# Lower parts of two weight tiles made by GpSimd instead of VectorE during the recurrent mixer's evacuations

## The diff under test

GpSimd makes the first two of the three lower parts: the same subtraction, on the same tiles and slots, followed by the same release of the raw buffer. VectorE signals at the mixer's entry (splits_over) that its earlier splits are done, and GpSimd waits for that once. The two calls in front of the evacuations are gone from VectorE; the third, near the end, stays.

```diff
         def rk_vector(dve, n, l):
             d_ = dve.drain
+            dve.drain().then_inc(f["splits_over"], 1)
             dve.wait_ge(f["in_act"], 14)
...
             for d in range(2):
-                refill_vector(dve, n + d + 1)
                 rk_evacuate_vector(dve, d)
...
+        LAYER_TILES = 6 * FG + IN_TILES + 4
+
+        def rk_pool(pool, n, l):
+            pool.wait_ge(f["splits_over"], 1)
+            pool.drain()
+            n = l * LAYER_TILES + 3 * FG + IN_TILES
+            for d in range(2):
+                m = n + d + SPLIT
+                take(pool, hi_ready[m % RAW])
+                pool.tensor_tensor(wlo[:, m % SPLIT, :], raw[:, m % RAW, :], whi[:, m % SPLIT, :], ALU.subtract) \
+                    .then_inc(split_ready[m % SPLIT], 1)
+                pool.drain().then_inc(raw_free[m % RAW], 1)
...
+        POOL["rwkv"] = rk_pool
```

More of the change, by code:

```diff
@@ L161 @@
          "xt_ready", "pos_in", "angles", "decay_in", "grow_in", "x_out"]
-LAYER_FLAGS = ["in_act", "in_dve", "ret_put", "mla_put", "k_copied", "ret_gated", "rk_vsb", "part_y", "part_added", "rot", "roped", "ret_scores", "ret_decayed", "ret_o", "ret_sq", "ret_ms", "ret_rt", "mla_w", "mla_sq",
+LAYER_FLAGS = ["in_act", "in_dve", "ret_put", "mla_put", "k_copied", "ret_gated", "rk_vsb", "splits_over", "part_y", "part_added", "rot", "roped", "ret_scores", "ret_decayed", "ret_o", "ret_sq", "ret_ms", "ret_rt", "mla_w", "mla_sq",
                "mla_ms", "mla_rt", "mla_normed", "qkv", "qk_copied", "mla_rot", "mla_roped", "mla_scores", "mla_max",
```

## The computation

```python
h = x + 0.5 * ffn(rmsnorm(x, ffn1_norm))        # ffn1
u = rmsnorm(h, mix_norm) @ w_in                 # mix_in: conv, retention, recurrent, attention parts
y = concat(conv(u), rwkv_bidirectional(u), retention(u), mla(u)) @ w_out   # rwkv, out
h = h + y
h = h + 0.5 * ffn(rmsnorm(h, ffn2_norm))        # ffn2
```

## Where the time went without the edit

| | |
|---|---|
| median of three runs | 2761.27 us (2760.13 to 2761.35) |
| the profiled execution: its own time, its span | 2762.98 us, 2761.2 us |
| busy share of the span | TensorE 96%, weight load 82%, VectorE 73%, ScalarE 53%, GpSimd 3% |
| all lower parts from raw buffers (L314) | 394 of them, 902.5 us on VectorE, mean 2291 ns |

### Profiler output for the unedited kernel

One profiled execution on the slowest core, in us unless ns is written; L12 is line 12 of the kernel. 1 busy time (PEld: TensorE's weight loads), 2 busy tenths in 40 slices (PEclk: granted clock), 3 DMA queues, 4 the chain that ended last, 5 costly groups with the idle time before them and its releaser, 6 DMA issues.

```text
span 2761.2 us, 46458 instructions
## 1 busy us (share of the span) xinstructions
PE 2652.7 (96%) x18240; PEld 2264.5 (82%) x18240; DVE 2003.5 (73%) x1862; ACT 1472.2 (53%) x1433; POOL 87.6 (3%) x82
## 2 busy tenths in 40 slices
PE   8999999999999989999999888999999999999998
PEld 7889887888889888888889886787777878787876
DVE  6665876666666956676667755888888878888887
ACT  4444514444444504455446623676666666676766
POOL 6000005000000000000000000000000000000000
PEclk9999999999999999999999998999999999999999
DMA  8564313655563305655564305999999989999993
GB/s 280 193 196 137 111 49 123 197 183 183 184 188 124 112 19 169 195 187 172 188 196 140 123 2 192 348 348 346 322 338 346 345 318 343 347 342 342 335 338 121
DMA packets 343040, 602.00 MB, mean 218 GB/s; under 512 B 12000, under 2 KB 180832, under 8 KB 342752
## 3 DMA queue, kind: packets, MB, share of 16 engines
q1 hardware_dynamic: 335264, 590.85, 63.0%
q10 hardware_dynamic: 7616, 8.85, 1.0%
HBM read 598.61 MB, written 1.05 MB: 217 GB/s over the span
## 4 chain that ended last, share of the span: by engine, by line
PE 54%; DMA 27%; DVE 10%; ACT 4%; DVEq 2%; issue 2%; another core or an unknown queue 1%; ACTq 0%; PEldq 0%; SPq 0%; PEld 0%; POOLq 0%
DMA raw<-in_ffn_w_down 16%; PE ps L2804 13%; PE ps L2833 7%; PE ps L2808 6%; DVE wlo L314 5%; DMA raw<-in_dn_w_in 4%; PE ps L973 3%; PE ps L2838 3%; PE ps L565 3%; PE ps L589 3%; ACT whi L310 3%; DMA raw<-in_w_in 2%; DVEq L316 2%; PE ps L568 2%; DMA U<-in_moe_w_down 1%
## 5 line engine op out<-in xcount | busy, mean ns | idle before, releaser
L314 DVE TENSOR_TENSOR wlo<-raw,whi 128x2048 fp32r<-128x2048 f32 (+1 forms) x394 | 902.5, 2291 | 202.4 <-ACT whi L310 189.6
L310 ACT CAST whi<-raw 128x2048 fp32r<-128x2048 f32 (+1 forms) x394 | 751.5, 1909 | 314.6 <-DMA raw<-in_ffn_w_down 142.7
L2804 PE MATMUL ps<-whi,xboth 128*128 128x512 f32 x1792 | 462.9, 401 | 5.4 <-remote 2.9
L565 PE MATMUL ps<-xboth,whi 128*128 128x512 f32 x1680 | 420.8, 392 | 0.0
L2804 PEld LDWEIGHTS ps<-whi,xboth 128*128 128x128 f32 x1792 | 332.6, 189 | 81.6 <-issue 16.1
L565 PEld LDWEIGHTS ps<-xboth,whi 128*128 128x128 f32 x1680 | 305.3, 189 | 57.1
L314 DVE TENSOR_TENSOR wlo<-U,whi 128x2048 fp32r<-128x2048 f32 x112 | 256.4, 2289 | 69.8 <-ACT whi L310 67.0
L310 ACT CAST whi<-U 128x2048 fp32r<-128x2048 f32 x112 | 213.9, 1909 | 91.7 <-DMA U<-in_moe_w_up 78.3
L2808 PE MATMUL ps<-wlo,xboth 128*128 128x512 f32 x896 | 241.5, 391 | 5.3 <-issue 5.3
L568 PEld LDWEIGHTS ps<-xboth,wlo 128*128 128x128 f32 x1680 | 229.2, 190 | 16.4
L568 PE MATMUL ps<-xboth,wlo 128*128 128x256 f32 x1680 | 234.2, 282 | 0.0
(11 more groups left out here) (523 smaller groups left out, 3631.9 us busy)
## 6 DMA issues: line engine op xcount, KB each, us to landing
raw<-in_moe_w_gate SPq DMA_DIRECT2D x58, 1024.0 KB, 5.5
raw<-in_moe_w_up SPq DMA_DIRECT2D x56, 1024.0 KB, 5.6
U<-in_moe_w_up SPq DMA_DIRECT2D x56, 1024.0 KB, 6.1
U<-in_moe_w_down SPq DMA_DIRECT2D x56, 1024.0 KB, 5.1
raw<-in_ffn_w_gate SPq DMA_DIRECT2D x55, 1024.0 KB, 5.4
raw<-in_ffn_w_up SPq DMA_DIRECT2D x55, 1024.0 KB, 5.3
raw<-in_ffn_w_down SPq DMA_DIRECT2D x55, 1024.0 KB, 5.0
work<-in_moe_w_gate SPq DMA_DIRECT2D x54, 1024.0 KB, 5.6
```

The lines of the kernel that those rows point to most:

```text
L310: act.copy(whi[:, n % SPLIT, 0:width], buf[:, 0:width]).then_inc(hi_ready[n % RAW], 1)
L314: dve.tensor_tensor(wlo[:, n % SPLIT, 0:width], buf[:, 0:width], whi[:, n % SPLIT, 0:width], ALU.subtract).then_inc(split_ready[n % SPLIT], 1)
L565: pe.matmul(ps[:, first_bank + b, :], whi[:, n % SPLIT, c * GW + b * P:c * GW + (b + 1) * P], xboth[:, c].rearrange("p a t -> p (a t)"), s ...
L2804: pe.matmul(dst, part[:, k * C // 2 + c, xhalf(q)], whi[:, (m + k) % SPLIT, c * EW:(c + 1) * EW], start=(k == 0 and c == 0 and part is xhi ...
```

## A guess before measuring

The prediction took TensorE to be as full as VectorE in the mixer, 0.5 us to win per layer; weighed against contention, +0.9 us a layer, +1.8 in all on 2761.3, gave 2763.0 us, range 2759.5 to 2769.5.

## Measured

The edit hardly moved the run time (+0.45%).

The kernel takes 2773.97 us (median of 5 runs, 2771.57 to 2774.95) against 2760.86 us (5 runs) before: 13.1 us more, a ratio of 1.0045 with a 95% interval of 1.0032 to 1.0058. The profiled execution took 2774.95 us, its span is 2772.4 us.

A forecast was written before the change was run, and what follows sets the result against it.

The forecast's parts named there:

- only 0.5 us a layer to win: Recurrent mixer: TensorE is just as full, so the last copy before it goes on starts 0.5 us earlier per layer.
- GpSimd's subtraction at up to 5.9 us: Moved lower parts: 2048 elements take up to 5.9 us on GpSimd, estimated as eight times 0.74 us for 256.
- one 1.14 us multiplication: Earlier trace: a VectorE multiplication of two SBUF operands took 1.14 instead of 0.69 us beside a 256-element GpSimd instruction.
- a hold of a whole instruction: Scalings and additions around the first evacuation: VectorE waits out GpSimd's instruction; each layer loses 2 to 3 us of slack and beyond.
- taking turns: Same scalings and additions: VectorE and GpSimd alternate, and each layer loses next to nothing.
- +0.9 us a layer: Both mixers: expected net cost after weighing a whole-instruction hold against turns, +1.8 us in all.
- two full holds: Strongest way to slower: both GpSimd instructions hold VectorE to their ends, evacuations come 3.3 us later per layer, 2768 us.
- the freed 4.6 us on VectorE: Ahead of the two evacuations: two lower parts of 2.29 us leave VectorE per layer; all but 0.5 us becomes slack.
- the late parts cost nothing: Lower parts made on GpSimd are not wanted until the mixer is over, so GpSimd's own slowness costs nothing.

The follow-up runs named there:

- first part alone: Against the kernel before, only the first of the two lower parts on GpSimd, the second back on VectorE: 2767.07 us, ratio 1.0017.
- second after the scalings: Against the changed kernel, GpSimd's second subtraction waits for VectorE's fourth scaling of the second direction: 2763.13 us, ratio 0.9995 to the kernel before.

## Looking back

### Why the prediction was wrong

The prediction was 2763.0 us, 2759.5 to 2769.5, most likely within 0.2%. The time is 2773.97 us, 13.1 us slower. The main cause: each GpSimd subtraction of 128x2048 (4.54 to 4.64 us) holds a VectorE instruction with two SBUF operands to its very end. The two of a layer caught two neighbouring scalings of the second direction, 3.72 and 5.00 us instead of 0.69 each. TensorE then stood 4.9 us for the first evacuation and ran its next blocks at half the granted clock, 5.15 instead of 2.67 us. With the same two subtractions begun after the evacuations' last additions, where every VectorE instruction has a PSUM operand, the kernel took 2763.03 us against 2762.50 for the one before; cut into eight pieces at the old place it took 2761.15 us.

- **That TensorE, as full as VectorE, leaves only 0.5 us a layer to win: right.** In the run with the subtractions in the solve, TensorE's wait before the solve's second product fell from 1.15 to 0.65 us in the first layer (from 0.75 to 0.65 us in the second) and the time did not measurably change.
- **GpSimd's subtraction at up to 5.9 us: a little high.** It measured 4.54 to 4.64 us. The 0.74 us of 256 elements were those of an addition, and scaling them by eight counts eight times what does not grow with the length: cut into eight pieces, the two subtractions took 14.05 instead of 9.20 us, waits for VectorE included. The Trainium skill, page "GPSIMD Engine Reference", section "Elementwise — side-by-side cycle accounting", has 4497 ns for an addition of 2048 float32 elements; the trace agrees: 1 to 3% longer.
- **That one 1.14 us multiplication might mean a hold of a whole instruction, or might mean taking turns: this is the step that failed.** The sum was put between the two, at +0.9 us a layer. It is a hold of the whole instruction: the held scalings end 0.54 us after GpSimd's instruction, whether they had lost 3.0 or 4.3 us, and with 256-column pieces a held scaling lost 0.53 us. The Trainium skill, page "SBUF — State Buffer", section "SBUF: two separate sides", says that the port pair that the two engines share is "an exclusive lock, not a bandwidth split", which the one that starts first keeps for its whole instruction, and that among VectorE's instructions it concerns those in a two-port mode or, against a GpSimd instruction that reads SBUF, those with two SBUF inputs. With that rule the trace agrees on both counts: 5.00 us for a two-SBUF scaling, 0.67 us for an instruction with a PSUM operand beside the same kind of subtraction.
- **That even two full holds would cost 3.3 us a layer (2768 us): mis-sized, at 7.2 and 5.4 us.** The prediction gives no working for the 3.3. The two holds of the first layer measured 7.3 us in sum; had all of VectorE's 4.6 us of freed time lain ahead of them, 2.7 us would have been left. What it had wrong is where they fall. GpSimd's second subtraction started 0.28 us after its first had ended, ahead of the second scaling, and held VectorE again, so both holds lay ahead of the signal that TensorE waits for. Made to wait for the fourth scaling, it held an addition behind that signal: TensorE stood 0.59 us and the kernel took 2763.13 us, against 2764.44 for the one before. And the sum had no term for the clock. In the first layer 4.9 us of standing and 2.5 us of half clock, less 0.5 us at the later wait, make 6.9 of the measured 7.2; the mixer's last product, 1.92 instead of 1.61 us, accounts for the rest.
- **That the freed 4.6 us on VectorE were slack to be spent on holds: half right.** Only the first part's 2.4 us lay ahead of the signal that TensorE waits for; 7.3 us of holds lay there too, and 7.3 - 2.4 = 4.9 us is close to what TensorE stood (4.92 us). The second part's time came free behind it.
- **That the late parts cost nothing: right.** Finished 14 us later still, in the solve, they cost nothing that can be measured.

The trace of the kernel before could have decided between a hold and taking turns, had the ends of the instructions been compared and not their lengths. Near 25 and 449 us of its span GpSimd makes additions of 256 elements, both operands in SBUF, beside VectorE's work. Two of them, each with the VectorE instruction that began inside it:

```profile
24.69 0.73 POOL L810 TENSOR_TENSOR work<-work 128x256 f32<-128x256 f32 x1
25.19 0.78 DVE L679 TENSOR_TENSOR work<-work,turn 128x512 f32<-128x512 f32 x1
...
448.71 0.97 POOL L810 TENSOR_TENSOR work<-work 128x256 f32<-128x256 f32 x1
449.00 2.83 DVE L314 TENSOR_TENSOR wlo<-raw,whi 128x2048 fp32r<-128x2048 f32 x1
```

This multiplication lost 0.09 us; the one of 1.14 us that the prediction read, begun at 38.87 us beside an addition of 38.72 to 39.46 us, lost 0.45. Both end 0.55 us behind GpSimd's addition. The lower part ends 2.15 us behind it and takes 2.29 us alone. A VectorE instruction that ends a fixed time behind GpSimd's, however much it lost, has been held to its end.

How much of the 13.1 us is the clock, in the whole time, was not isolated. With TensorE's wait filled by matmuls of zeros the mixers became 4.9 us shorter, but a later stage of the profiled execution lost 5.7 us, and the kernel took 2775.14 us against 2764.44 for the one before. With the first part alone on GpSimd the kernel took 2767.07 us against 2762.50, 4.6 us more, of which the mixers explain next to nothing; that remainder is open.

### What to carry to other kernels

Before work goes to GpSimd beside VectorE, list what VectorE runs in that time by operands: beside a GpSimd instruction on two SBUF operands, as here, instructions with two SBUF operands wait until it has ended, here up to 4.3 us, those with one in PSUM do not. Put the GpSimd work beside the latter, or cut it into pieces no longer than the wait that can be borne. Where an engine is already waiting for VectorE's signal, count only the slack ahead of that signal, and for TensorE add the slower clock after a stop to the price of the stop (here after 4.9 us; after 0.6 us there was none).

### What the runs showed of the hardware that was not expected

- GpSimd's second subtraction began 0.28 us after its first had ended and 0.18 us ahead of VectorE's next scaling, so two subtractions in a row held two VectorE instructions in a row, one behind each. With eight pieces, too, VectorE ran one held instruction behind a piece and was then held by the next.
- The hold goes the other way as well: in the trace of the kernel before, a GpSimd addition of 256 elements (0.73 to 0.74 us alone) that began at 65.62 us, 0.01 us after a lower part on VectorE, took 2.88 us and ended 0.60 us behind it.
- After 4.9 us of standing TensorE ran at a granted clock of 0.50 for the next 5.2 us; after 0.6 us (first part alone, second after the scalings) its blocks took 1.96 us as before.
- Forty small matmuls in the mixers went with gaps of up to 6.3 us instead of 2.8 in TensorE's stream in the mixture of experts, some 900 us later, and the profiled execution lost there the 4.9 us that it had won. The cause is not shown.
